# Turning the row blocks of x by transposing DMAs instead of by matmuls against the identity

**Trace summary.** One profiled execution on the slowest core, in us unless ns is written; L12 is line 12 of the kernel. 1 busy time (PEld: TensorE's weight loads), 2 busy tenths in 40 slices (PEclk: granted clock), 3 DMA queues, 4 the chain that ended last, 5 costly groups with the idle time before them and its releaser, 6 DMA issues.

```text
span 1019.4 us, 17896 instructions; the slowest of 8 cores (1013.9 to 1019.4 us)
## 1 busy us (share of the span) xinstructions
PE 935.2 (92%) x6077; PEld 478.5 (47%) x6184; DVE 724.6 (71%) x821; ACT 646.3 (63%) x940; POOL 166.6 (16%) x219
## 2 busy tenths in 40 slices
PE   1878879999999999999999999999999999999976
PEld 1565335544554445544554445544554445544433
DVE  4854568757967677757967677757967677757947
ACT  6566567567674777557674777557674677557524
POOL 1300102211140112201140112202140112201020
PEclk9978799999999999999999999999999999999999
DMA  8925703239340763239340762239340672039144
GB/s 251 227 53 167 106 1 103 64 82 201 126 131 1 151 181 102 66 71 211 124 134 1 150 181 99 69 76 202 126 135 2 147 183 98 8 75 220 37 165 166
DMA packets 36953, 119.56 MB, mean 117 GB/s; under 512 B 4160, under 2 KB 8960, under 8 KB 36864
## 3 DMA queue, kind: packets, MB, share of 16 engines
q1 hardware_dynamic: 25920, 85.24, 24.5%
q0 software_dynamic: 10800, 33.10, 19.8%
q10 hardware_dynamic: 144, 0.07, 0.0%
HBM read 88.57 MB, written 33.55 MB: 120 GB/s over the span
## 4 chain that ended last, share of the span: by engine, by line
PE 75%; DVE 8%; ACT 6%; issue 5%; DMA 4%; POOL 1%; SPq 0%; DVEq 0%; ACTq 0%; POOLq 0%
PE ps_all L1321 26%; PE ps_all L1509 21%; PE ps_all L1300 8%; PE ps_all L1314 6%; PE ps_all L1452 3%; PE ps_all L1287 3%; DMA wkv<-w_kv 2%; PE ps_all L1430 2%; ACT ld L429 1%; ACT PT L467 1%; DMA xn<-x 1%; PE ps_all L1400 1%; ACT L467 1%; DVE late L859 1%; DVE late L829 1%
## 5 line engine op out<-in xcount | busy, mean ns | idle before, releaser
L1321 PE MATMUL ps_all<-hT,wi 128*128 128x512 bf16 x1602 | 370.0, 383 | 9.1 <-issue 2.7
L1321 PEld LDWEIGHTS ps_all<-hT,wi 128*128 128x128 bf16 x1664 | 159.2, 99 | 190.4 <-issue 13.0
L1509 PE MATMUL ps_all<-late,Gt 128*128 128x512 bf16 x993 | 233.7, 382 | 9.0 <-DVE Gt L904 5.5
L1509 PEld LDWEIGHTS ps_all<-late,Gt 128*128 128x128 bf16 x1024 | 94.2, 98 | 131.2 <-issue 29.7
L882 DVE SCALAR_TENSOR_TENSOR late<-ps_all,st_out,gpost 128x1024 f32<-128x1024 f32 x64 | 82.0, 1281 | 83.5 <-ACT st_out L494 83.5
L485 ACT ACTIVATE hb<-ps_all 128x1024 bf16<-128x1024 f32 x64 | 65.4, 1023 | 60.5 <-PE ps_all L1509 59.9
L1205 POOL DMA_DIRECT2D late<-x x56 | 47.8, 854 | 334.5 <-DVE late L882 334.5
L1300 PE MATMUL ps_all<-wi,hT 128*128 128x384 bf16 x512 | 94.5, 329 | 1.7 <-DVE Um L787 0.7
L1192 POOL TENSOR_TENSOR st_in<-st_in,small 128x1 f32<-128x1 f32 x72 | 50.6, 702 | 244.6 <-ACT ld L429 244.6
L436 ACT ACTIVATE hT<-ps_all 128x1024 bf16<-128x1024 bf16 x64 | 65.8, 1029 | 35.6 <-PE ps_all L1287 19.8
L782 DVE TENSOR_SCALAR hb<-xn,st_in 128x1024 bf16<-128x1024 f32 x67 | 50.1, 758 | 46.6 <-POOL st_in L1192 45.9
(11 more groups left out here) (141 smaller groups left out, 1171.6 us busy)
## 6 DMA issues: line engine op xcount, KB each, us to landing
out<-late SPq DMA_DIRECT2D x64, 512.0 KB, 4.8
xn<-x SPq DMA_DIRECT2D x59, 512.0 KB, 3.9
late<-x POOLq DMA_DIRECT2D x56, 512.0 KB, 6.4
Gt<-w_in SPq DMA_DIRECT2D x9, 512.0 KB, 17.6
xn<-mem SPq DMA_DIRECT2D x8, 512.0 KB, 3.6
wi<-x SPq DMA_DIRECT2D x8, 512.0 KB, 9.1
late<-w_out POOLq DMA_DIRECT2D x8, 256.0 KB, 13.3
Gt<-w_in SPq DMA_DIRECT2D x2, 768.0 KB, 10.1
```

What stands on the lines that cost most here:

```text
L1321: ins = e.matmul(bank.v([[1, 512]], off=512 * h), lhsT=wi.v([[1, 128]], off=dc * 2048 + col), rhs=hT.v([[1, 512]], off=dc * 1024 + 512 * h ...
L1509: ins = e.matmul(out_bank(n, j).v([[1, 512]], off=512 * h), lhsT=Gt.v([[1, 128]], off=c * 1024 + j * 128), rhs=wo.v([[1, 512]], off=c * 10 ...
```

**Starting point.**

| what | value |
|---|---|
| time, median of 3 runs | 1018.99 us (1018.0 to 1022.9) |
| span of the profiled execution, slowest core | 1019.4 us (cores 1013.9 to 1019.4) |
| busy in the span | PE 935.2 us (92%), DVE 724.6 (71%), ACT 646.3 (63%), POOL 166.6 (16%) |
| busy from 480 to 600 us | PE 117.09, DVE 89.45, ACT 79.06, POOL 22.26 of 120 us; DMA share 0.46 |
| attention and output projection, 555 to 592 us | PE 35.75, DVE 21.87, ACT 25.72 of 37 us; DMA share 0.65 |
| gate phase, 592 to 627 us | PE 33.15, DVE 30.67, ACT 24.85 of 35 us; DMA share 0.43 |
| granted TensorE clock from 480 us to 960 us | 1.00 |

**Reference program.**

```
h = rmsnorm(x, g_pre)                      # x: (32, 2048, 1024) f32
proj = h @ w_in                            # 1024 -> 2048
val, gate = proj[..., :1024], proj[..., 1024:]
y_pool = pool_mixer(val[..., :384])        # causal window means, then a linear map
y_ssm  = s5_mixer(val[..., 384:768])       # diagonal state space, gelu, GLU
y_att  = memory_attention(val[..., 768:])  # 4 heads into 256 memory tokens
y = concat([y_pool, y_ssm, y_att]) * silu(gate)
x = x + rmsnorm(y @ w_out, g_post)
```

**Patch.** For tiles 1 to 7 the eight row blocks of x are transposed by one DMA each, issued by SP (`turn_x`); the blocks of tile 0 and of `mem` stay with TensorE. `hT` becomes two homes used by turns, each shared with three output buffers of the tile of the same parity, so `turn_x` waits for the stores of two tiles before, and `out_norm` waits for the last gate chunk. `hT` is now laid out block by block, and the projections read it in four runs of 128 columns. Blocks are taken in the order 6, 7, 0, 1, ..., 5. Scaling and squaring move to earlier places: for each tile up to five of its blocks are squared ahead of the gate phase of the tile before, and the fifth and sixth are scaled by DVE at the start of that gate phase, ahead of `carry_in(n, 2)`. SP issues the third and fourth turn after the sixth store. `Um` of tiles 1 to 7 moves into the area of `PT` and `yaT`, and the result of the gelu goes to `Hs`.

```diff
+        slot_a = raw("slot_a", 4096, F32)
         xn = [sb(f"xn{k}", 1025, F32) for k in range(3)]
         hb = [sb(f"hb{k}", 1024, BF16) for k in range(2)]
...
+        yaT = Area(py_t[:, 1024:2048].bitcast(BF16))
+        Um = [Area(Tg.base)] + [Area(py_t[:, 0:1536].bitcast(BF16))] * (N - 1)
+        junk = sb("junk", 1026, BF16)
         ld_t = raw("ld", 514, F32)
         ld = Area(ld_t[:, 0:512])
...
+        slots = [slot_a[:], slot_b]
+        hTs = [Area(s.bitcast(BF16)) for s in slots]
+        lpos[0] = 8192
         TT = carve(4 * 516, F32)
         GI, GR, T3 = (Area(TT.base[:, 516 * k:516 * k + 516]) for k in (1, 2, 3))
         Hs = [carve(2 * 512, BF16) for _ in range(2)]
         SB = carve(1056, F32)
...
+        def order(n):
+            return (6, 7, 0, 1, 2, 3, 4, 5) if n else tuple(range(8))
+
+        def of_tile(n):
+            f = [("x", n, j) for j in order(n)]
+            m = [("m", tiles[n][0], j) for j in range(2)]
+            if tiles[n][1]:
+                return f
+            return f[:4] + m + f[4:] if n else f + m
+
+        fronts = [f for n in tn for f in of_tile(n)]
         fpos = {f: q for q, f in enumerate(fronts)}
         U = range(4)
 
...
+        x_t = [sig(f"x_turned{k}", [f for q, f in enumerate(fronts) if q % 2 == k and not by_pe(f)], 16) for k in range(2)]
+        hT_cp = sig("hT_copied", [(0, j) for j in range(8)])
...
+            def turn_x(front):
+                q = fpos[front]
+                _, n, j = front
+                e.wait_ge(fr_h.sem, fr_h.at(*front))
+                if n == 1 and j == 6:
+                    e.wait_ge(kmm.sem, kmm.at(2))
+                    e.wait_ge(k_cp.sem, k_cp.at(5))
+                    e.wait_ge(w3_cp.sem, w3_cp.at(1))
+                elif n > 1 and j < 6:
+                    e.wait_ge(out_st[j // 2].sem, out_st[j // 2].at(n - 2, j // 2 + 4))
+                elif n > 1:
+                    e.wait_ge(gmm.sem, gmm.at(n - 2, 7))
+                e.dma_start_transpose(out=hTs[n % 2].v([[128, 8], [1, 128]], off=1024 * j),
+                                      in_=hb[q % 2].v([[128, 8], [1, 128]])).then_inc(x_t[q % 2].sem, 16)
+
+            def load_next(front):
+                if fpos[front] + 3 < len(fronts):
+                    load_front(fronts[fpos[front] + 3])
...
+            F = of_tile(1)
+            for f in F[:4]:
+                turn_x(f)
+                load_next(f)
+            for f in F[4:]:
+                turn_x(f)
+                load_next(f)
...
             for n in range(1, N):
-                q0 = fpos["x", n, 0] if tiles[n][1] else fpos["m", tiles[n][0], 0]
-                for f in fronts[q0 + 3:fpos["x", n, 7] + 4]:
-                    load_front(f)
-                for j in range(8):
+                F = of_tile(n + 1) if n + 1 < N else []
+                new = n + 1 < N and tiles[n + 1][1] == 0
+                for f in F[:2]:
+                    turn_x(f)
+                    load_next(f)
+                if F:
+                    load_next(F[2])
+                for j in range(6):
                     store(n - 1, j)
+                if F:
+                    turn_x(F[2])
+                    load_next(F[3])
+                    turn_x(F[3])
+                store(n - 1, 6)
+                for f in F[4:6]:
+                    if not new:
+                        turn_x(f)
+                    load_next(f)
+                store(n - 1, 7)
+                if F:
+                    turn_x(F[6])
+                    load_next(F[6])
+                if new:
+                    turn_x(F[7])
+                    load_next(F[7])
+                for f in F[8 if new else 7:]:
+                    turn_x(f)
+                    load_next(f)
...
-            def hT_copy(n, j):
-                e.wait_ge(fr_t.sem, fr_t.at("x", n, j))
-                if n > 0 and j == 0:
-                    e.wait_ge(gmm.sem, gmm.at(n - 1, 7))
-                e.activation(out=hT.v([[1024, 8], [1, 128]], off=j * 128), in_=tr[j % 2].v([[128, 8], [1, 128]]),
+            def hT_copy(j):
+                e.wait_ge(fr_t.sem, fr_t.at("x", 0, j))
+                e.activation(out=hTs[0].v([[1, 1024]], off=j * 1024), in_=tr[j % 2].v(),
                              func=AF.Copy).then_inc(hT_cp.sem, 1)
...
-                if c == 0:
-                    e.wait_ge(utr.sem, utr.at(n, 2))
-                e.activation(out=Um.v([[16, 8], [384, 8], [1, 16]], off=c * 128),
+                e.activation(out=Hs[c % 2].v([[16, 8], [128, 8], [1, 16]]),
                              in_=(pX if c else pS).v([[128, 8], [16, 8], [1, 16]]), func=AF.Gelu_apprx_tanh).then_inc(gelu.sem, 1)
 
...
+                F = of_tile(n + 1) if n + 1 < N else []
+                late_f = of_tile(n)[6:] if n == 1 else of_tile(n)[9:]
+                for j in range(6):
+                    glu_tanh(n - 1, j)
+                    if j < len(late_f):
+                        square(late_f[j])
                 decay_rows(n, 0)
                 q_copy(n, 0)
                 ug_copy(n, 0)
                 ug_copy(n, 1)
                 q_copy(n, 1)
                 ug_copy(n, 2)
+                for f in F[:3]:
+                    square(f)
                 for k in range(3):
...
                     den_inverse(n, u)
+                    if F and u in (1, 2):
+                        square(F[u + 2])
...
             def h_scale(front):
                 q = fpos[front]
                 o = 4 * (q % 3)
-                if q >= 2:
+                if q >= 2 and by_pe(fronts[q - 2]):
                     e.wait_ge(fr_t.sem, fr_t.at(*fronts[q - 2]))
+                elif q >= 2:
+                    e.wait_ge(x_t[q % 2].sem, x_t[q % 2].at(*fronts[q - 2]))
                 e.wait_ge(fr_r.sem, fr_r.at(*front))
                 e.tensor_scalar(out=hb[q % 2].v(), in0=xb[xk(q)].v([[1, 1024]]), scalar1=st_in.v([[1, 1]], off=o + 1),
                                 scalar2=32.0, op0=ALU.mult, op1=ALU.mult).then_inc(fr_h.sem, 1)
...
                 if part == 0:
                     e.wait_ge(scan.sem, scan.at(n, c, 1))
                     if c == 2:
-                        e.wait_ge(ymm.sem, ymm.at(n, 0))
+                        e.wait_ge(ytr.sem, ytr.at(n, 0))
+                    elif n > 0:
+                        e.wait_ge(ytr.sem, ytr.at(n - 1, 2 - c))
...
                 if j >= 4:
                     e.wait_ge(out_st[k].sem, out_st[k].at(n, j - 4))
+                elif j < 3:
+                    e.wait_ge(gmm.sem, gmm.at(n, 7))
                 elif n > 0:
...
             def gate_phase(n):
-                q = (fpos["x", n, 7] if n > 0 else 9) + 1
+                F = of_tile(n + 1) if n + 1 < N else []
                 new = n + 1 < N and tiles[n + 1][1] == 0
+                i0 = 4 if n else 0
                 window_sum(n, 0)
-                if new:
-                    h_scale(fronts[q])
-                    h_scale(fronts[q + 1])
+                for f in F[i0:i0 + 2]:
+                    h_scale(f)
                 carry_in(n, 2)
                 rotate_in(n, 2, 0)
                 rotate_in(n, 2, 1)
                 if new:
...
                 pool_gate(n, 0)
-                if n + 1 < N:
-                    h_scale(fronts[q])
-                    h_scale(fronts[q + 1])
+                for f in F[i0 + 2:i0 + (4 if new or n == 0 else 3)]:
+                    h_scale(f)
                 window_sum(n, 1)
                 pool_gate(n, 1)
-                if n + 1 < N:
-                    h_scale(fronts[q + 2])
+                for f in F[8 if new else (7 if n else 4):][:1]:
+                    h_scale(f)
                 if n == 0:
                     for k in range(3):
                         e.wait_ge(wo_ld.sem, wo_ld.at(7))
                         e.tensor_scalar(out=wo.v([[1, 1024]], off=(3 + k) * 1024),
                                         in0=wo.v([[1, 1024]], off=(3 + k) * 1024), scalar1=0.5, scalar2=None,
                                         op0=ALU.mult).then_inc(wo_scaled.sem, 1)
+                    h_scale(F[5])
...
-                for j in range(8):
-                    if j + 3 < 8:
-                        h_scale(("x", n, j + 3))
-                    if j < 6:
-                        glu_mult(n - 1, j)
+                F = of_tile(n + 1) if n + 1 < N else []
+                late_f = of_tile(n)[6:] if n == 1 else of_tile(n)[9:]
+                for p, j in enumerate(order(n)):
+                    if p < 6:
+                        glu_mult(n - 1, p)
                     u_copy(n, j)
+                    if p < len(late_f):
+                        h_scale(late_f[p])
                 window_sum(n - 1, 2)
                 pool_gate(n - 1, 2)
                 state(n, 0)
+                for f in F[:2]:
+                    h_scale(f)
                 out_norm(n - 1, 0)
                 out_norm(n - 1, 1)
                 att_scale(n, 0)
+                for f in F[2:3]:
+                    h_scale(f)
```

(154 more changed lines are left out.)

117 lines of the change are left out of this document (48 added, 69 removed).

**Estimate beforehand.** TensorE was taken to bound the kernel where the change acts: 1019 us, less 24.6 for the removed transposes, plus 8 for late gate phases, gives about 1002 us, range 989 to 1036.

**Effect.** Change in run time: +4.6%.

The changed kernel takes 1067.11 us (median of 4, 1062.9 to 1070.8) against 1020.94 us (median of 4) for the kernel before: ratio 1.0456, 95% interval 1.0419 to 1.0494. It is slower, and the time lies above the range that was given.

A forecast was written before the change was run, and what follows sets the result against it.

The forecast's parts named there:

- TensorE is the bound, and each block gives back 0.44 us: TensorE, busy 117.09 of 120 us: transposes of a block hold it 0.44 us; removing 56 blocks' transposes saves 24.6 us.
- A turn lands in 4 to 7 us: Each of 56 added transposing DMAs of 256 KB lands in 4 to 7 us, estimated from a plain load's 3.9 us.
- The chain is late by 2 us in four gate phases, and the memory projections hide it in the others: Gate phase: two scalings, 1.40 us, ahead of the rotations; 8 us in all, nothing in tiles followed by a new sequence.
- Nothing for the rest: Outside the four gate phases charged 2 us each, the change was counted as adding no time.
- The strongest way to a slower kernel: Turns land in 10 us or more under stores and accumulating loads: 5 us more in seven gate phases, about 1037; slower 0.24.

**Why the prediction was wrong.**

The main cause: in the gate phases of tiles 1 to 6 DVE, which works its program in order, now has two scalings ahead of the rotations that TensorE needs, and these scalings wait for buffers that two late transfers free. Against what would be left had only the transposes gone, these six phases lost 54 us, and the stretches between them another 17. With those scalings, and one that waited for a late square, moved off that place, the memory blocks taken earlier and one store issued earlier, all 56 transposing DMAs kept, the kernel took 1005.2 us; as changed it took 1067.1, before the change about 1019.

**TensorE is the bound, and each block gives back 0.44 us.** Right, with the size a little too large. A block gave 0.45 us where it stood between two products of the GLU, and eight blocks gave 3.14 us for a whole tile where nothing new waited, 0.39 us a block. Seven tiles are 22 us, of the 24.6 counted.

**A turn lands in 4 to 7 us.** Right in the median (3.7 and 4.8 us), wrong where it counted. In a quiet stretch a turn lands in 3.1 us, in the gate phase of tile 3 the third took some 12 us (issued at 497.88 us, its buffer written again at 509.96) and the fourth 13.3. The figure came from the median of a plain load, and a median says nothing of the two turns that stand on the chain: they start in the stretch where the accumulating loads and stores fill the DMA engines (share 1.03).

**The chain is late by 2 us in four gate phases, and the memory projections hide it in the others.** This is the step that failed. It put 8 us on the gate phases of tiles 0, 2, 4 and 6, for two scalings of 0.7 us each, and nothing on those of tiles 1, 3 and 5. Over what would be left had only the transposes gone, the phases of tiles 2, 4 and 6 lost 24.2 us, those of tiles 1, 3 and 5 29.8 us, and that of tile 0, where no late turn is waited for, 2.7 us, which stayed in every run and whose cause is open. I had named the wait for the buffers, but gave it no time of its own: they are freed at the end of a row of transfers, in tile 3 accumulating load 7.9 us, store 6.9, turn, turn 13.3. Putting the two scalings behind the rotations in tiles 2, 4 and 6 alone took 22 us off (1045.4 us). In tiles 1, 3 and 5 the two blocks are memory blocks, and there I took their old place for a proof that they cost nothing. They stood there before, but their buffers were then freed by transposes of TensorE and not by late turns: in tile 3 the first waited for nothing and the second 0.51 us, against 6.20 and 2.68 us in the changed kernel. Nor did the memory projections hide it. TensorE waited 14.8 us in these three phases for the scaled memory blocks, and 8.1 us more for their copies, which wait for the store of block 7.

**Nothing for the rest.** Wrong too. DVE also waited 5.7 to 6.6 us in tiles 1, 3 and 5 for a block whose square ScalarE now makes one gate chunk later, and was then late for the GLU; moving that scaling as well gave 12 us (1045.4 to 1033.6). And the store of block 7 was issued behind work that waits for the sixth scaling, while the memory blocks' new home is that very output buffer. Taking the memory blocks earlier, with blocks five and six scaled behind the rotations and that store ahead of the turns in tiles 1, 3 and 5, gave the last 28 us (1033.6 to 1005.2). How much of the 28 us the store alone is worth was not measured. The stretch behind tile 0 lost 3.8 us in the changed kernel and more in the last one, and the runs don't show why.

**The strongest way to a slower kernel: turns that land in 10 us or more, 35 us.** The right place and, in the main, the right mechanism; it was priced at 5 us for each of seven phases and given a chance of 0.24. The measured phases of tiles 1 to 6 lost 4 to 12.5 us, 9 on average, and 17 us were lost outside them, which this way did not have. The chance was too low: the chain of transfers could have been added from the page of the kernel before, where accumulating loads landed in 6.4 us and stores in 4.8, and the third turn waits for both.

```profile
out<-late SPq DMA_DIRECT2D x64, 512.0 KB, 4.8
...
late<-x POOLq DMA_DIRECT2D x56, 512.0 KB, 6.4
```

**Is it the transposing, or the place?** Mostly the place. With plain copies in place of the turns the kernel still took 1052.9 us; some 14 us hang on the transposing. With the accumulating loads left out no turn took over 6.7 us, and the time was 1032.1 us (one execution), still above the kernel before: TensorE still waited 11.4 us for the copies of the memory blocks, which wait for the store of block 7, and 2.9 us at the start of the GLU in each of tiles 1, 3 and 5 behind the late square.

**The clock adds to the waits.** The prediction had no term for it. In the 16 us of tile 3 that hold TensorE's waits of 3.2 and 2.4 us the mean granted clock was 0.84, against 1.00 in the 16 us before, and the 16 matmuls behind them took 4.79 us in place of 3.63, so some of them ran at 1.2 GHz. It came out in the total: PE was busy 940 us in the changed kernel and 922 us in the one without these waits, for the same matmuls. So a phase lost more than its waits add up to: that of tile 3 lost 10.8 us with some 9 us of waits in it.

**What to carry to other kernels.**

Before an operation is moved ahead of a critical chain in an engine's program, ask what it waits for, not what it costs: add up the whole row of transfers that frees its buffer, with the landing times of the busiest stretch and not the medians. A wait in an in-order program delays all that stands behind it, and in this kernel, bound by TensorE, part of it was paid again in clock. If a good change comes out slower, look first for such a place: here moves in the order of work alone turned 1067 into 1005 us.

**What the runs showed of the hardware.**

A turn of 256 KB (one transposing DMA of a row block) isn't a plain copy to the DMA engines. It makes 1056 packets where a plain copy makes 144 ((85056 - 33984) / 56 more). By the share of the hardware queue in each span, 35.5% of 1067.6, 27.6% of 1055.3 and 24.5% of 1019.4 us, a turn takes the time of all 16 engines for 2.3 us and a plain copy for 0.74 us, 113 against 354 GB/s. As these shares include what the transfers lose to each other, they are rough. The Trainium skill, "Advanced Engine Details and Errata", section "X-Bar Transpose (TRN2)", says that transposing DMAs are as fast as regular ones on this chip. The runs don't bear that out for this shape, and the measurement decides. SP also takes 1.22 us to issue a turn and 0.47 us for the plain copy, and the issue of a turn up to 9.9 us beside the traffic of a gate phase (a plain copy at most 1.03 us), as the view of the line shows for 32 of the turns (issue time in ns, least, median and most):

```profile
L388 SPq DMA_TRANSPOSE late<-hb x32: 1216/1228/9947, 141.1 to 908.7; - x32
```

Of the 46 us by which the change made the kernel slower, only some 14 hang on this difference between a turn and a copy.
